# The end of a two-model kernel: last products in column halves, squares in three parts, stores from two queues

### What does this kernel compute?

```python
def _rmsnorm(x, g):
    x32 = x.astype(jnp.float32)
    y = x32 * lax.rsqrt(jnp.mean(x32 * x32, axis=-1, keepdims=True) + EPS)
    return (y * g.astype(jnp.float32)).astype(x.dtype)

def second_block(...):
    for l in range(DEPTH_2):
...
        h2 = _rmsnorm(x, norm_mlp[l])
        x = x + jnp.square(jax.nn.relu(h2 @ w_ff1[l])) @ w_ff2[l]
    return _rmsnorm(x, norm_final)
```

### Which lines change?

Block 1's products of the last weight half are made in two column halves: columns 0 to 255 into the panel as before, columns 256 to 511 into a bank of their own, each with a signal. The squares of block 1's last 512 columns are taken in two pieces, so that there are three in all (`ss_parts`). VectorE adds up the sums of squares in GpSimd's place, and finishes block 0, scaling included, before block 1. VectorE's first update of block 1 is still 512 columns wide and takes what the earlier halves left in the panel; the second adds the separate bank to the last 256. ScalarE scales columns 0 to 383 and issues their stores itself; VectorE scales the other 640, whose stores SyncE issues.

```diff
@@ -239,6 +239,7 @@
 PADS = 5
 X_UPDATES = 2 * (1 + 2 * LAYERS)
+LAST_SPLIT = 384
 class Turns:
@@ -440,6 +441,7 @@
         low = stat[:, 223:224]
         rstd_sq = st(232, 2)
         ss_last = st(238, 2)
+        ss_parts = st(252, 4)
         rstd_half = st(234, 2)
         minus_one = st(236, 2)
         coef_of_spans = stat[:, 240:252].rearrange("p (i u j) -> p i u j", i=2, j=3)
@@ -531,7 +533,10 @@
         y_high = sem("high_part_of_outputs_ready")
         squared = sem("squares_of_relu_ready")
         first_block_done = sem("first_block_of_last_panel_done")
+        last_half_done = sem("second_half_of_second_block_done")
         last_columns = sem("last_columns_of_result_ready")
+        last_squares = sem("squares_of_last_columns_ready")
+        last_sum = sem("sum_of_last_squares_ready")
         last_root = sem("last_row_rstd_ready")
         result_high = sem("first_half_of_result_ready")
         result_ready = sem("second_half_of_result_ready")
@@ -857,10 +862,9 @@
                     sp.dma_start(ring[:, slot, :], a["w_layers"][l * N_HALVES + (N_HALVES + i)]).then_inc(half_loaded[slot], 16)
             for b in range(NB):
-                for c, ready in enumerate((result_high, result_ready)):
-                    cs = slice(c * 512, (c + 1) * 512)
-                    sp.wait_ge(ready, b + 1)
-                    sp.dma_start(out.rearrange("(b p) d -> b p d", p=P)[b][:, cs], tok[:, b, cs]).then_inc(stored, 16)
+                cs = slice(LAST_SPLIT, D)
+                sp.wait_ge(result_ready, b + 1)
+                sp.dma_start(out.rearrange("(b p) d -> b p d", p=P)[b][:, cs], tok[:, b, cs]).then_inc(stored, 16)
             sp.wait_ge(stored, 64)
             sp.wait_ge(par_loaded, 16 * LAYERS)
             for s in range(SLOTS):
@@ -938,7 +942,7 @@
                         def low_weights(k, b):
                             return pe.matmul(ps[:, b, 0:width], of[0][:, 4 * i + k, b * P:(b + 1) * P], lo[:, k, :], start=False,
-                                             stop=(i == len(halves) - 1 and k == 3))
+                                             stop=(i == len(halves) - 1 - (by_block and b == 1) and k == 3))
                         for quarter in range(4):
                             if quarter < 2:
@@ -963,13 +967,16 @@
                         continue
                     if by_block and i == len(halves) - 1:
                         wait_parts(part, half)
-                        for b in range(NB):
+                        second, _ = tile_for(part, "n00")
+                        for b, cs, to, ended in ((0, slice(0, 512), ps[:, 0, :], first_block_done), (1, slice(0, 256), ps[:, 1, 0:256], done),
+                                                 (1, slice(256, 512), second[:, 0:256], last_half_done)):
+                            own = cs.start > 0
                             for k in range(4):
                                 high, low = (t[:, 4 * i + k, b * P:(b + 1) * P] for t in of)
-                                pe.matmul(ps[:, b, 0:width], high, hi[:, k, :], start=False, stop=False)
-                                pe.matmul(ps[:, b, 0:width], high, lo[:, k, :], start=False, stop=False)
-                                mm = pe.matmul(ps[:, b, 0:width], low, hi[:, k, :], start=False, stop=(k == 3))
-                            mm.then_inc(done if b else first_block_done, 1)
+                                pe.matmul(to, high, hi[:, k, cs], start=(own and k == 0), stop=False, skip_group_check=cs.stop == 256)
+                                pe.matmul(to, high, lo[:, k, cs], start=False, stop=False, skip_group_check=cs.stop == 256)
+                                mm = pe.matmul(to, low, hi[:, k, cs], start=False, stop=(k == 3), skip_group_check=cs.stop == 256)
+                            mm.then_inc(ended, 1)
                         continue
                     for k in range(4):
                         first, last = i == 0 and k == 0, i == len(halves) - 1 and k == 3
@@ -1854,12 +1861,19 @@
                 if b:
                     act.wait_ge(squares, 4 * LAYERS + 2 + b)
                 act.activation(unused, x[:, b, 0:512], ACT.Square, scale=D ** -0.5, accum_out=ss[:, b:b + 1]).then_inc(squares, 1)
-            for b in range(NB):
-                act.wait_ge(last_columns, b + 1)
-                act.wait_ge(squares, 4 * LAYERS + 4 + b)
-                act.activation(unused, x[:, b, 512:D], ACT.Square, scale=D ** -0.5, accum_out=ss_last[:, b:b + 1]).then_inc(squares, 1)
+            pieces = ((0, 512, 1024), (1, 512, 768), (1, 768, 1024))
+            for n, (b, s, e) in enumerate(pieces):
+                act.wait_ge(last_columns, n + 1)
+                if n:
+                    act.wait_ge(last_squares, n)
+                act.activation(unused[:, 0:e - s], x[:, b, s:e], ACT.Square, scale=D ** -0.5, accum_out=ss_parts[:, n:n + 1])\
+                   .then_inc(last_squares, 1)
+                if n == 1:
+                    continue
                 act.wait_ge(last_root, b + 1)
-                act.activation(tok[:, b, 0:512], tok[:, b, 0:512], ACT.Identity, scale=rstd[:, b:b + 1]).then_inc(result_high, 1)
+                act.activation(tok[:, b, 0:LAST_SPLIT], tok[:, b, 0:LAST_SPLIT], ACT.Identity, scale=rstd[:, b:b + 1]).then_inc(result_high, 1)
+                act.wait_ge(result_high, b + 1)
+                act.dma_start(out.rearrange("(b p) d -> b p d", p=P)[b][:, 0:LAST_SPLIT], tok[:, b, 0:LAST_SPLIT]).then_inc(stored, 16)
         @block.vector
@@ -2168,20 +2182,37 @@
                 v.wait_ge(gain_loaded, 16 * (LAYERS + 1))
                 for b in range(NB):
                     v.tensor_tensor(tok[:, b, 0:512], x[:, b, 0:512], gain[:, 0:512], ALU.mult)
+                v.wait_ge(squares, 4 * LAYERS + 4)
+                v.tensor_scalar(ss, ss, 1.0, EPS, ALU.mult, ALU.add)
                 v.drain()
                 buffer = panel[last.turn("panel", "down1")[0]]
-                for b in range(NB):
-                    if b == 0:
-                        v.wait_ge(first_block_done, 1)
+
+                def last_piece(b, s, e, of, to):
+
+                    v.scalar_tensor_tensor(x[:, b, s:to], of, rstd_sq[:, b:b + 1], x[:, b, s:to], ALU.mult, ALU.add)
+                    v.drain().then_inc(last_columns, 1)
+                    v.tensor_tensor(tok[:, b, s:e], x[:, b, s:e], gain[:, s:e], ALU.mult)
+                    v.drain()
+
+                def last_rows(b, piece):
+
+                    v.wait_ge(last_squares, piece + 1)
+                    if b:
+                        v.tensor_scalar(ss_last[:, b:b + 1], ss_parts[:, piece:piece + 1], ss[:, b:b + 1], ss_parts[:, 1:2], ALU.add, ALU.add)
                     else:
-                        panel_of(v, last, "down1")
-                    v.scalar_tensor_tensor(x[:, b, 512:D], buffer[:, b, :], rstd_sq[:, b:b + 1], x[:, b, 512:D], ALU.mult, ALU.add)
-                    v.drain().then_inc(last_columns, 1)
-                    v.tensor_tensor(tok[:, b, 512:D], x[:, b, 512:D], gain[:, 512:D], ALU.mult)
-                    v.drain()
-                for b in range(NB):
+                        v.tensor_scalar(ss_last[:, b:b + 1], ss_parts[:, piece:piece + 1], ss[:, b:b + 1], None, ALU.add)
+                    v.drain().then_inc(last_sum, 1)
                     v.wait_ge(last_root, b + 1)
-                    v.tensor_scalar(tok[:, b, 512:D], tok[:, b, 512:D], rstd[:, b:b + 1], None, ALU.mult).then_inc(result_ready, 1)
+                    v.tensor_scalar(tok[:, b, LAST_SPLIT:D], tok[:, b, LAST_SPLIT:D], rstd[:, b:b + 1], None, ALU.mult).then_inc(result_ready, 1)
+
+                v.wait_ge(first_block_done, 1)
+                last_piece(0, 512, 1024, buffer[:, 0, :], 1024)
+                last_rows(0, 0)
+                panel_of(v, last, "down1")
+                last_piece(1, 512, 768, buffer[:, 1, :], 1024)
+                v.wait_ge(last_half_done, 1)
+                last_piece(1, 768, 1024, tile[last.turn("tile", "n00")[0]][:, 0:256], 1024)
+                last_rows(1, 2)
             def next_columns(part, name, c, scale=None):
@@ -2653,15 +2684,9 @@
                         inverse_root(crs, cna[:, :, 1], 1.0, conv_rstd, half_power[:, 0:2])
                 g.wait_ge(squares, l * 4 + 6)
                 inverse_root(rstd, ss, 1.0 / D, rstd_ready, half_power[:, 0:2])
-            g.wait_ge(squares, 4 * LAYERS + 4)
-            g.tensor_scalar(ss, ss, 1.0, EPS, ALU.mult, ALU.add)
-            g.drain()
             for b in range(NB):
-                at = slice(b, b + 1)
-                g.wait_ge(squares, 4 * LAYERS + 4 + b + 1)
-                g.tensor_tensor(ss_last[:, at], ss_last[:, at], ss[:, at], ALU.add)
-                g.drain()
-                g.tensor_tensor(rstd[:, at], ss_last[:, at], half_power[:, 0:1], ALU.pow).then_inc(last_root, 1)
+                g.wait_ge(last_sum, b + 1)
```

(1 more changed line is left out.)

### Where does the old version spend its time?

The page is one execution under the profiler, slowest core; times in us unless marked ns, Lnnn a source line. Parts: engine busy times, 40 slices in busy tenths (PEclk is TensorE's granted clock), DMA queues, the critical chain, the costliest instruction groups (busy, mean ns, idle before and its releaser), DMA issues.

```text
span 1162.3 us, 16035 instructions
## 1 busy us (share of the span) xinstructions
PE 1143.5 (98%) x6223; PEld 951.8 (82%) x6223; DVE 824.2 (71%) x1252; ACT 590.9 (51%) x747; POOL 138.9 (12%) x153
## 2 busy tenths in 40 slices
PE   7999999999999999999999999999999999999997
PEld 5888777787898877878888888998777878888886
DVE  4566656666689899787777554599899787777443
ACT  5654564643435576633645433526766534555332
POOL 1232131200003133100000000003134000000000
PEclk9999999999999999999999999999999999999999
DMA  9656464558545867655555655546677654655640
GB/s 305 224 181 208 135 226 134 168 166 291 177 149 187 248 177 211 193 181 181 181 182 186 215 204 181 181 149 216 183 204 224 188 181 145 217 182 181 217 163 37
DMA packets 41628, 219.65 MB, mean 189 GB/s; under 512 B 4343, under 2 KB 14071, under 8 KB 16903
## 3 DMA queue, kind: packets, MB, share of 16 engines
q1 hardware_dynamic: 39392, 204.62, 51.3%
q0 software_dynamic: 1824, 13.78, 6.2%
q10 hardware_dynamic: 336, 0.22, 0.1%
HBM read 217.41 MB, written 1.20 MB: 188 GB/s over the span
## 4 chain that ended last, share of the span: by engine, by line
PE 75%; issue 15%; DVE 4%; DVEq 2%; DMA 2%; ACT 1%; POOL 0%; POOLq 0%; ACTq 0%
PE panel L936 33%; PE panel L940 16%; PE panel L1026 5%; PE tile L1040 4%; PE panel L1029 3%; PE panel L1003 3%; PE panel L1002 3%; PE panel L1001 3%; DVE area L2267 2%; DMA area_parts<-in_onehot_dram 1%; PE heads_out L1213 1%; PE tile L1273 1%; DVEq L2337 1%; PE heads_out L1359 1%; DVEq L2120 1%
## 5 line engine op out<-in xcount | busy, mean ns | idle before, releaser
L650 DVE TENSOR_TENSOR ring_parts<-ring,ring_parts 128x2048 fp32r<-128x2048 f32 (+1 forms) x173 | 392.1, 2271 | 160.9 <-ACT ring_parts L608 157.3
L608 ACT ACTIVATE ring_parts<-ring 128x2048 fp32r<-128x2048 f32 (+1 forms) x185 | 348.9, 1888 | 255.7 <-PE panel L940 202.1
L936 PE MATMUL panel<-ring_parts,hT 128*128 128x512 f32 (+2 forms) x1360 | 332.1, 390 | 2.1 <-DVE hT L1945 1.2
L936 PEld LDWEIGHTS panel<-ring_parts,hT 128*128 128x128 f32 x1360 | 243.8, 188 | 58.7 <-issue 10.6
L936 PE MATMUL panel<-ring_parts,area_parts 128*128 128x512 f32 x736 | 178.6, 391 | 0.0
L940 PE MATMUL panel<-ring_parts,hT 128*128 128x512 f32 (+2 forms) x680 | 172.7, 388 | 0.0
L936 PEld LDWEIGHTS panel<-ring_parts,area_parts 128*128 128x128 f32 x736 | 138.1, 188 | 29.5
L940 PEld LDWEIGHTS panel<-ring_parts,hT 128*128 128x128 f32 x680 | 123.0, 188 | 25.9 <-issue 2.5
L1026 PE MATMUL panel<-hT,ring_parts 128*128 128x512 f32 x512 | 129.9, 393 | 0.0
L2267 DVE SCALAR_TENSOR_TENSOR area<-area,cw 128x256 f32<-128x256 f32 x240 | 104.9, 498 | 2.9
L1026 PEld LDWEIGHTS panel<-hT,ring_parts 128*128 128x128 f32 x512 | 91.6, 189 | 15.9
(11 more groups left out here) (255 smaller groups left out, 1132.5 us busy)
## 6 DMA issues: line engine op xcount, KB each, us to landing
ring<-in_w_layers_dram SPq DMA_DIRECT2D x140, 1024.0 KB, 5.0
ring<-in_w_first_dram SPq DMA_DIRECT2D x40, 1024.0 KB, 5.1
ring_parts<-in_w_layers_dram POOLq DMA_DIRECT2D x12, 1024.0 KB, 8.8
area<-bias_rows SPq DMA_DIRECT2D x16, 160.0 KB, 3.3
ring<-in_w_layers_dram SPq DMA_DIRECT2D x4, 560.0 KB, 4.3
area<-bias_rows SPq DMA_DIRECT2D x16, 96.0 KB, 2.8
area<-bias_rows SPq DMA_DIRECT2D x1, 1536.0 KB, 11.0
area<-in_gains_dram SPq DMA_DIRECT2D x3, 512.0 KB, 5.9
```

What stands on the lines that cost most here:

```text
L608: act.activation(ring_lo[:, SLOTS + hi, 0:w], ring[:, slot, 0:w], ACT.Copy).then_inc(high_ready, 1)
L650: g.tensor_tensor(ring_lo[:, slot, 0:w], ring[:, slot, 0:w], ring_lo[:, SLOTS + hi, 0:w], ALU.subtract).then_inc(low_ready, 1)
L936: pe.matmul(ps[:, b, 0:width], t[:, 4 * i + k, b * P:(b + 1) * P], hi[:, k, :], start=(i == k == 0 and t is of[0]), stop=False)
```

### What were the times without the change?

| | |
|---|---|
| Time, median of 3 runs (lowest to highest) | 1163.54 us (1163.12 to 1164.33) |
| Profiled execution, span from first to last instruction | 1162.3 us |
| Share of the span busy: TensorE, VectorE, ScalarE, GpSimd | 98%, 71%, 51%, 12% |
| Granted TensorE clock, mean | 0.998 |
| VectorE update of block 0 / block 1 starts | 1153.12 / 1155.84 us |
| its gain product, 128x512, block 0 / block 1 | 1153.99, 0.69 us / 1156.70, 0.69 us |
| ScalarE square of 128x512, block 0 / block 1 | 1153.93, 0.63 us / 1156.65, 0.63 us |
| read of its sum, block 0 / block 1 | 1154.47, 0.18 us / 1157.19, 0.19 us |
| GpSimd sum, block 0 / block 1 | 1154.74, 0.19 us / 1157.45, 0.19 us |
| VectorE scaling of block 0 | 1157.47, 0.49 us |

### What was predicted before the run?

The last 9 us were taken as bound by TensorE, then a serial chain: last columns 1158.0, scaling finished about 1160.2, stores landing 2.1 to 2.4 us later; net 0.7 us later, 1164.2 us, range 1163.0 to 1165.3.

### Did it help?

The kernel needs nearly the same time, 0.14% more.

| | before | after |
|---|---|---|
| Time, median (lowest to highest), 21 runs each | 1163.66 us (1162.55 to 1164.76) | 1165.22 us (1164.5 to 1166.11) |
| Ratio, 95% interval | | 1.0014 (1.0007 to 1.002) |
| Span of the profiled execution | 1162.3 us | 1163.4 us |

The account below looks back on a forecast made before the run.

Parts of the forecast that it names:

- the main mechanism: VectorE, in order, finishes the first block before touching the second: the second's first update starts near 1156.3 instead of 1155.84.
- the stores: End of kernel: two last issues go out side by side at 1160.2, without the earlier 0.34 us issue ahead, landing 2.1 to 2.4 us later.
- the last column: Second block's updates on VectorE: last columns at 1158.0, against 1156.6 before.
- the end of the last scaling: Chain behind the last columns: scaling finished at about 1160.2, against 1159.13 before.
- the second block's first update: VectorE, after scaling 640 columns of the first block: starts near 1156.3, where it started at 1155.84.
- the two pieces from there to the last column: Second block: 0.75 us first update, about 0.4 for a 256-column gain product, 0.45 for the second update.
- the forecast's terms (0.6, 0.2, 0.6, 0.6): Behind the last columns: square of 256 columns and its read 0.6 us, sum 0.2, power 0.6, scaling of 640 columns 0.6.
- Products and squares: TensorE: 24 products of 256 columns at 0.12 us, about 2.9 us instead of 2.7; last square and read 0.6 instead of 0.8.
- the prediction's own way to a clearly slower kernel: ScalarE's issues or queue cost 2 to 3 us for first use, or hold up its squares: 1166.5 us; over 0.2% slower 0.07.

### Why was the prediction right, and where a term was off?

Predicted was no change within 0.2%, 0.7 us slower, 1164.2 us in a range of 1163.0 to 1165.3. Measured were 1165.22 us, 1.56 slower, ratio 1.0014 (1.0007 to 1.002). That is slower by more than the noise, and still within 0.2%. That the change stays within 0.2% and the main mechanism held; one term, the stores, had the wrong sign.

**Main cause: the chain for the last rows is 1.1 us longer, because VectorE takes the second block up late and then in two pieces.** VectorE finishes the first row block, with a wait for its root (the power -0.5 of its summed squares) and a scaling of 640 columns, before it looks at the second. The second block's first half is complete 1.4 us after the first block's update starts and is taken up at 3.0 us; in the kernel before the second block's only update started at 2.72. Then come two updates and a gain product in a row (0.75, 0.42, 0.48 us) where one update of 0.75 stood. Forecast was the last column 4.9 us after the first block's update, against 3.5 before; measured were 4.86 and 3.47. Forecast for the end of the last scaling was 1.07 us later than before, and 1.07 it is (7.08 against 6.01 us). That it fits to the last digit is luck: the second block's first update was forecast 3.2 us after the first block's and came at 3.01, the two pieces from there to the last column were forecast at 1.7 us and took 1.85, and behind the last column the forecast's terms (0.6, 0.2, 0.6, 0.6) add up to 2.0 us, to which it added 0.2 without naming them; 2.22 were measured, gaps between the instructions included.

Split and order each cost, and cost more together than the sum of both. With the products in one piece again, and all else as changed, the last root was ready after 5.57 us instead of 6.46 and the kernel took 1164.44 us; with the first block scaled last, and the split kept, 5.82 us and 1164.71; in the kernel before it is 5.29. So, with the rest of the change in place, it is 0.28 us over before without the split, 0.53 without the new order, and 1.17 with both. These are readings of one trace each; the medians fell by 0.8 and 0.5 us, inside intervals of about 1 us. The second case brought back no more because, as its trace has it, ScalarE in its turn scales the first block and issues its store before it squares the second block's early columns, and loses 0.37 us at the last square.

**Products and squares: as forecast.** The 24 products of 256 columns went at 0.12 us each, and TensorE was no longer what the second block waited for. The squares of half the columns save 0.2 us (0.42 instead of 0.63) behind the last column, as in the sum.

**The step that failed: the stores.** Forecast was that two last stores issued side by side by SyncE and ScalarE win back the 0.34 us that one issue had waited for the other, and land 2.1 to 2.4 us later. The issues did go out side by side (1159.4 and 1159.5), but from the end of the last scaling to the end of the span it took 3.93 us instead of 3.17, and ScalarE's store landed 3.5 us after its issue. ScalarE's queue is not to blame: with all four stores back on SyncE it was 4.07 us (1165.31 us in all), and the kernel before with ScalarE's stores alone had 2.96 us and took 1163.79, no change. Nor did the first store that ScalarE issues cost 2 to 3 us, the prediction's own way to a clearly slower kernel: its issues took 0.37 and 0.36 us. The cause is an 8 KB fetch of instructions. The change takes the summing from GpSimd, whose program becomes shorter, and a fetch that ran at about 1146 us, when the DMA engines were idle, now comes some 2 us after GpSimd's last work, among the packets of the last store; fifteen of the sixteen DMA engines are done by about 1161.7, and one works on for most of a microsecond. With three of GpSimd's instructions put back ahead of its last powers (a wait, a tensor-scalar and a drain, on columns that nothing reads), the fetch returned to its place and the stretch fell to 3.05 us, with the chain before it unchanged; with only the sums moved to VectorE in the kernel before, fetch and tail appeared (3.90 us) and the kernel took 1164.83 us, against 1163.70 for the kernel before beside it. So the fetch is worth 0.7 to 0.9 us in the traces. The medians agree in sign, 0.3 us in the first case and 1.1 in the second, with intervals of about 1 us to either side. Even without the fetch the second queue won back only 0.1 to 0.2 us of the stretch (3.05 and 2.96 us against 3.17) and not 0.34, for ScalarE's last store then landed 2.5 to 2.6 us after its issue.

Together, in the profiled executions: 1.07 us for the chain and 0.76 for the stores, 1.83 from the first block's last update to the end, against 1.56 in the medians. The time stayed in the range, 0.08 us below its top, because the chain came out as summed and the fetch, which was not in the sum at all, cost less than the margin of 1.1 us. That part is luck.

The Trainium skill, "Runtime: NRT & Kernel Launch", section "Instruction fetch mechanics", states that an engine's sequencer fetches its next block of code through a DMA queue of its own while it executes the current one, and that crossing a boundary is mostly hidden. The trace agrees in part: the fetch came when GpSimd's work was done and held up no instruction; hidden it was in the kernel before and not in the changed one, where it delays a store. The page gives blocks of 16 KiB; queue 8 moves that here (50 transfers, 0.82 MB), queue 14, which had the late fetch, half of it (26 transfers, 0.21 MB), and there the measurement decides.

The Trainium skill, "DMA: Bandwidth & Descriptors", section "Queues, rings and completion order", states that the queues of SyncE and ScalarE are rings on the same 16 DMA engines, which take turns among the rings. The runs agree: at the end both queues together move 360 to 400 GB/s, as SyncE's alone does, and the second queue gained 0.2 us in the kernel before, the wait between two issues and not a faster transfer.

### What carries over to other kernels?

Producing a half earlier pays only if the engine that takes it is free then: lay the in-order program of the consumer, and of the one behind it, beside the times at which the pieces come, before splitting anything. Halving columns on VectorE and ScalarE here saved 0.2 to 0.27 us of 0.63 to 0.75 for each operation, so two halves in a row cost more than the whole. In the last microseconds count the instruction queues too: removing instructions from an engine can move its code fetch into the final store.

### What did the runs show that was not expected?

- An 8 KB fetch of code in the middle of the last store lengthens it by 0.7 to 0.9 us, since the store is as late as its latest DMA engine. All five kernels with GpSimd's shorter code had it, with 3.66 to 4.07 us behind the last scaling; the three with the three instructions in place had 2.96 to 3.17.
- Where it falls is a matter of a few instructions: three instructions of GpSimd moved it by about 15 us.
- A store issue costs ScalarE 0.36 us of its own order, in which it squares nothing; SyncE, idle at the end, pays nothing for it.
